# Spreading the high-half products of two V tiles between column sums, score products and the norm row

## The edit

Three edits.

TensorE: `v_high` now issues a single product, numbered n from 0 to 31 (tile n // 16, feature block n % 16 // 2, part n % 2), and these are placed one or two at a time: n = 0 to 4 after the last five column sums, four for each `dots` call (two after each of its products), two in each `rstd_row`; n = 25 to 31 follow in a row. The first waits until VectorE has copied `wi` out of bank 4, a new semaphore `wi_copied`; products of tile 0 wait for the low part of their own feature block instead of all eight.

ScalarE: the two query copies come ahead of the issue of the two swap DMAs, and the two DMAs trade places.

VectorE: the copy of `wi` raises the new semaphore instead of the chain's.

```diff
+                def v_high(n):
+
+                    t, k, part = n // (2 * KD), n % (2 * KD) // 2, n % 2
+                    if t == 0 and k % 4 == 0:
+                        pe.wait_ge(self.hi_done, G_VB + k // 4 + 1)
+                    if t == 0:
+                        pe.wait_ge(q["xa_lo"], k + 1)
+                    pe.matmul(self.ps[:, 4 + t, :], self.xa[:, part, k, t * P:(t + 1) * P],
+                              self.w_hi[SLOT_OF[G_VB + k // 4]][:, k % 4 * BANK:(k % 4 + 1) * BANK],
+                              start=k + part == 0, stop=False)
                 for t in range(NT):
                     ins = pe.matmul(self.ps[:, 5, t:t + 1], self.acc[0][:, t * P:(t + 1) * P], self.ones[:, 0:1],
                                     start=True, stop=True)
+                    if t == 3:
+                        pe.wait_ge(q["wi_copied"], 1)
+                    if t >= 3:
+                        v_high(t - 3)
                 ins.then_inc(q["col_ready"], 1)
...
-                def dots(i):
+                def dots(i, n):
...
                     for c in range(2):
                         ins = pe.matmul(self.ps[:, (0 if i % 2 else 6) + c, :], self.qi[rows, hd // 2, :],
                                         keys[rows, c * HALF:(c + 1) * HALF], start=True, stop=True)
-                    ins.then_inc(q["dots_ready"], 1)
+                        if c:
+                            ins.then_inc(q["dots_ready"], 1)
+                        v_high(n + 2 * c)
+                        v_high(n + 2 * c + 1)
...
+                        if t % 2:
+                            v_high(13 + 6 * half + t // 2)
                     ins.then_inc(q["row_ready"], 1)
...
-                dots(0)
-                dots(1)
+                dots(0, 5)
+                dots(1, 9)
                 pe.wait_ge(q["col_rstd"], 1)
                 rstd_row(0)
-                dots(2)
+                dots(2, 15)
                 rstd_row(1)
-                v_high(0, 0, 3)
-                dots(3)
-                v_high(0, 3, KD)
-                v_high(1, 0, KD)
+                dots(3, 21)
+                for n in range(25, 4 * KD):
+                    v_high(n)
...
                 act.activation(self.kika[:, :], self.banks(0), ACT.Copy).then_inc(q["kika_done"], 1)
-                act.wait_ge(q["kika_done"], 1)
-                act.dma_start(self.kaki[0:HD, :], self.kika[HD:P, :]).then_inc(q["kaki_landed"], 16)
-                act.dma_start(self.kaki[HD:P, :], self.kika[0:HD, :]).then_inc(q["kaki_landed"], 16)
                 for b in range(2):
                     act.activation(self.qi[:, b, :], self.ps[:, 2 + b, 0:P], ACT.Copy).then_inc(q["q_idx"], 1)
+                act.wait_ge(q["kika_done"], 1)
+                act.dma_start(self.kaki[HD:P, :], self.kika[0:HD, :]).then_inc(q["kaki_landed"], 16)
+                act.dma_start(self.kaki[0:HD, :], self.kika[HD:P, :]).then_inc(q["kaki_landed"], 16)
...
-                link(dve, dve.tensor_scalar(self.wi, self.ps[:, 4, 0:IDX_HEADS], WI_SCALE, None, ALU.mult))
+                dve.tensor_scalar(self.wi, self.ps[:, 4, 0:IDX_HEADS], WI_SCALE, None, ALU.mult).then_inc(q["wi_copied"], 1)
+                dve.wait_ge(q["wi_copied"], 1)
```

More of the change, by code:

```diff
@@ L238, in __init__ @@
         names = ("gT_landed vis_landed own_landed gain_landed const vis_ready score_ready idx_scaled xa_hi xa_lo squared "
-                 "idx_ready col_ready col_rstd ka_scaled row_ready row_copied kika_done kaki_landed q_idx dots_ready "
+                 "idx_ready col_ready col_rstd ka_scaled row_ready row_copied kika_done wi_copied kaki_landed q_idx dots_ready "
                  "relu_done scored v_ready v_copied v_hi v_lo va_copied va_hi va_lo ka_hi ka_lo ka_ready qa_hi qa_lo q_stacked q_copied kb_ready kb_copied "
```

## The program it belongs to

```
a    = rms_norm(h, g[0])
proj = a @ w_in_even[i]
qa, ka, va, qi, ki, wi, qb, kb, vb = split(proj)

# (A) sparse attention: an indexer scores all keys, the best 256 stay
dots  = einsum('bqhd,bsd->bqhs', qi, ki) * 64 ** -0.5      # 4 heads of 64
score = einsum('bqh,bqhs->bqs', wi, relu(dots))
idx   = top_k(score, 256)

# (B) stick-breaking attention on qb, kb, vb (8 heads of 64)
```

## Baseline

| | |
|---|---|
| median of three runs | 544.17 us |
| the profiled execution's own time | 549.37 us |
| its span on the slowest core (core 1) | 547.6 us |
| spans of all cores | 536.6 to 547.6 us |
| TensorE busy | 494.3 us, 90% of the span |
| VectorE busy | 452.9 us, 83% |
| ScalarE busy | 334.2 us, 61% |
| GpSimd busy | 115.6 us, 21% |
| mean granted clock of TensorE, by core | 0.910 to 0.955 |

### Profiler output for the unedited kernel

How to read it: one execution, slowest core, us unless ns; L and a number is a source line. 1 busy time by engine, 2 the same in 40 slices (tenths; PEclk the granted TensorE clock), 3 DMA queues, 4 the chain that set the end, 5 groups by cost and what they waited for, 6 DMA issues and landing times.

```text
span 547.6 us, 7405 instructions; the slowest of 8 cores (536.6 to 547.6 us)
## 1 busy us (share of the span) xinstructions
PE 494.3 (90%) x2900; PEld 254.3 (46%) x2900; DVE 452.9 (83%) x573; ACT 334.2 (61%) x355; POOL 115.6 (21%) x69
## 2 busy tenths in 40 slices
PE   5999999997999698977999999599967989999994
PEld 3544555843454366543444444344533543444442
DVE  3964999669778999877768986799999888999794
ACT  5851552563454689756457866588749476768841
POOL 5710595753132186103000000000004000000000
PEclk9967999998699889979789999798999898989898
DMA  8999164020220227883999999878979998899921
GB/s 240 331 288 304 44 202 150 2 87 1 78 77 1 78 78 224 285 290 125 241 342 315 330 333 348 284 278 290 333 242 329 340 361 279 288 330 338 345 81 38
DMA packets 19794, 122.53 MB, mean 224 GB/s; under 512 B 2480, under 2 KB 3632, under 8 KB 6320
## 3 DMA queue, kind: packets, MB, share of 16 engines
q1 hardware_dynamic: 19456, 121.54, 67.3%
q10 hardware_dynamic: 304, 0.53, 0.4%
HBM read 120.88 MB, written 0.52 MB: 222 GB/s over the span
## 4 chain that ended last, share of the span: by engine, by line
PE 57%; DVE 24%; DMA 7%; ACT 6%; issue 4%; SPq 2%; POOL 0%; ACTq 0%; DVEq 0%; POOLq 0%
DVE w_lo L297 11%; PE ps L330 11%; PE ps L331 10%; PE ps L332 10%; DMA w_stage<-weights 7%; ACT w_hi L291 3%; PE ps L633 2%; PE ps L728 2%; DVE cum L1315 2%; PE ps L701 2%; PE ps L337 2%; PE ps L339 2%; PE ps L338 2%; PE ps L609 2%; PE ps L613 2%
## 5 line engine op out<-in xcount | busy, mean ns | idle before, releaser
L297 DVE TENSOR_TENSOR w_lo<-w_stage,w_hi 128x2048 bf16<-128x2048 f32 (+1 forms) x91 | 206.6, 2307 | 21.1 <-ACT w_hi L291 21.0
L291 ACT ACTIVATE w_hi<-w_stage 128x2048 bf16<-128x2048 f32 (+1 forms) x101 | 187.4, 1892 | 13.4 <-DMA w_stage<-weights 13.3
L330 PE MATMUL ps<-w_hi,featT 128*128 128x512 bf16 x256 | 104.7, 409 | 1.7 <-issue 1.1
L331 PE MATMUL ps<-w_lo,featT 128*128 128x512 bf16 x256 | 104.6, 408 | 0.0
L332 PE MATMUL ps<-w_hi,featT 128*128 128x512 bf16 x256 | 104.3, 407 | 0.0
L297 POOL TENSOR_TENSOR w_lo<-w_stage,w_hi 128x2048 bf16<-128x2048 f32 x12 | 49.0, 4084 | 27.3 <-ACT w_hi L291 27.0
L523 POOL TENSOR_TENSOR gains<-gain,gain 128x1024 f32<-128x1024 f32 x3 | 7.1, 2358 | 184.7 <-DVE lo_tok L1508 158.9
L332 PEld LDWEIGHTS ps<-w_hi,featT 128*128 128x128 bf16 x256 | 26.6, 104 | 35.0 <-issue 16.4
L330 PEld LDWEIGHTS ps<-w_hi,featT 128*128 128x128 bf16 x256 | 26.5, 104 | 34.3 <-issue 14.5
L331 PEld LDWEIGHTS ps<-w_lo,featT 128*128 128x128 bf16 x256 | 26.5, 103 | 30.2 <-issue 13.0
L1255 DVE TENSOR_SCALAR_CACHE_REDUCE junk<-score,small 128x1024 bf16<-128x1024 f32 x31 | 39.6, 1278 | 1.0
(11 more groups left out here) (206 smaller groups left out, 902.4 us busy)
## 6 DMA issues: line engine op xcount, KB each, us to landing
w_stage<-weights SPq DMA_DIRECT2D x102, 1024.0 KB, 9.8
xT<-xT SPq DMA_DIRECT2D x8, 512.0 KB, 9.5
gain<-gains SPq DMA_DIRECT2D x7, 512.0 KB, 9.4
w_idx<-w_idx SPq DMA_DIRECT2D x8, 194.0 KB, 8.7
sw<-spatial_w SPq DMA_DIRECT2D x1, 1024.0 KB, 9.8
v_gain<-v_rows SPq DMA_DIRECT2D x1, 1024.0 KB, 12.5
v_bias<-v_rows SPq DMA_DIRECT2D x1, 1024.0 KB, 13.7
vis<-hidden SPq DMA_DIRECT2D x1, 512.0 KB, 19.9
```

The source lines that it names most:

```text
L291: eng.activation(hi, src, ACT.Copy).then_inc(self.hi_done, 1)
L297: eng.tensor_tensor(self.w_lo[SLOT_OF[g]][:, a:b], self.stage[STAGE_OF[g]][:, a:b], self.w_hi[SLOT_OF[g]][:, a:b], ALU.subtract).then_inc( ...
L330: pe.matmul(out, x_hi, hi, start=first, stop=False)
L331: pe.matmul(out, x_hi, lo, start=False, stop=False)
```

## Timing with the edit

New time over old: 0.9953, so close to no change.

The changed kernel took 541.13 us (median of 20 runs) against 544.34 us for the kernel before beside it: ratio 0.9953 [0.9933, 0.9974], a gain of 0.5%, about 2.6 us. The forecast was 539.3 us, a gain of 4.9. Three more comparisons on other chips gave 0.9916 [0.9885, 0.9948], 0.9931 [0.9903, 0.9960] and 0.9937 [0.9911, 0.9963]: 3.4 to 4.6 us. So the change is faster everywhere. The first comparison lies clearly short of the forecast ratio of 0.991; the intervals of the other three contain it or just reach it. Ratios here, and the means of spans further down, use only executions in which neither half of the chip was slowed. The measured time lies in the range of 535.5 to 545.5 and outside the forecast's own 537.0 to 540.5.

What follows compares the result with a forecast made beforehand. TensorE's slow-clock stretch from 30.6 to 47.7 us was taken to bound the kernel: full-clock end 46.3 plus 4.3 gives 50.6 against 55.5, gain 4.9, so 539.3 us; range 535.5 to 545.5, the forecast's own 537.0 to 540.5.

Steps and rivals of the forecast that it cites:

- One of the text's signs of being wrong: Query and key copies before the stick-breaking scores: the forecast is wrong if VectorE no longer waits for TensorE there.
- The work at 2.4 GHz ends at 46.3: Sums to last V product: 16.85 us of work from 29.45 at full clock, ending at 46.3 instead of 55.53.
- four `dots`: two took 6.87 at 1.2 GHz, so 1.71 each: Term for the four score calls at 2.4 GHz: 1.71 us each, 6.85 in all.
- The rise is 0.35 us into: Fourth `dots` of core 1 before: 2.06 us instead of 1.71, so clock back 2.9 us after the first V product.
- the no-fall rival: V products among the sums hold the clock; gain 7.5 us, then bound by swapped keys: 536.7 us; chance 0.12.
- the late-rise rival: One third of V products is too thin; 12 to 16 us slow, gain 3.2 to 0.9: 541.9 us; chance 0.18.
- the rival in which the clock does not care: Clock ignores what is executed, returns as late as before: 17.1 us slow, gain 0.7, 543.5 us; chance 0.06.
- I stretch the 0.9 to 2.9 us by three: Clock's rise after V products, a third of the mixed work: 2.6 to 8.7 us from 31.0 on.
- The slowest of eight cores counts: Reason for taking the upper end of the slow-time estimate: 8.6 us at 1.2 GHz in place of 17.1.
- L: Time at 1.2 GHz in the changed stretch, ending it L/2 later; 8.6 us taken, 4 to 11 as range, chance 0.52.
- The wait for swapped keys: Ahead of the third `dots`: TensorE would stand 1.7 us on core 1 at 2.4 GHz, nothing to 3 elsewhere.
- worth nothing alone: Query copies ahead of swap DMAs on ScalarE: TensorE is held until 31.6 anyway, so no gain; kept as cover.

Runs made afterwards that it cites:

- the second repeat: The changed kernel again, no edit, against the kernel before on another chip; yardstick for the next three experiments there: 0.9931 [0.9903, 0.9960].
- the first profile: First profiled execution of the changed kernel, against the kernel before; the comparison it belongs to gave 541.13 us against 544.34, 0.9953.
- the repeats: The changed kernel three more times, no edit, on three more chips against the kernel before: 0.9916, 0.9931 and 0.9937.
- the first repeat: The changed kernel again, no edit, against the kernel before on another chip: 0.9916 [0.9885, 0.9948].

## Review

### Why the prediction was right or wrong

**What bounds the kernel, and that the gain passes on: right.** The distance from the last V product to the stick-breaking scores is 62.06 us before and 62.07 after, VectorE still waits for TensorE at the key copies, and behind the scores the gain passes on one to one. One of the text's signs of being wrong did show: at the query copies VectorE does not wait any more. It costs nothing, as the keys come later.

**The work at 2.4 GHz ends at 46.3: too early by 1.8 us.** Core 2 of the changed kernel never fell, did not wait for keys and ended at 48.1. The term that failed is "four `dots`: two took 6.87 at 1.2 GHz, so 1.71 each". The 6.87 us hold 0.4 us at full clock (30.6 to 31.0), and a `dots` wholly at 1.2 GHz took 3.71, so 1.86 at full; the earlier trace rows had 1.98 for it in full clock already. Measured: 2 x 1.05 = 2.10 for the two score products, and 0.54, not 0.44, for the two V products behind each, where one kind follows the other. That is 3.18 instead of 2.59 a `dots`, 2.4 us for four; the sums with V products took 1.7 us instead of 2.1. "The rise is 0.35 us into" the fourth `dots` of core 1 came from the same price, and is near the truth by luck: 7.70 us at 0.98 from 47.70 on the earlier trace rows leave 0.3 us at half clock.

**The clock: that it decides was right; both steps of the estimate failed.** The text expected the fall "still on most cores" and took 8.6 us at 1.2 GHz for it. The early fall came on 8 of 32, and there it lasted 13.7 to 17.1 us, on some cores past the 45 us that the text named as a sign of being wrong (to 48.2 us on two cores of the second repeat). So on 19 cores the no-fall rival held, on the eight the late-rise rival, for two of them with the 17.1 us of the rival in which the clock does not care, and on the other five came a late fall that no rival had. "I stretch the 0.9 to 2.9 us by three" has no support: in the kernel before the clock rose 0.7 to 3.1 us behind the first V product, but its slow stretches lasted 13.7 or 17.1 us, the same as here with V products from the start. Whether they bring the rise about at all is therefore not shown; what is shown is that they prevent falls. The sum with the right terms holds roughly: core 6, which reached its first `dots` 0.5 us behind core 2, comes to 48.6 + 13.7 / 2 = 55.4, measured 54.8. A core that falls for 17.1 us gains nothing (two ended at 57.0 and 57.1, and before it was 55.2 to 57.9); one that does not fall gains some 7.5, the very bound that the prediction set for it.

**"The slowest of eight cores counts": right as a rule, wrong in use.** One value of L was taken for all. The cores are spread over two cases, and the time follows the worst: mean 5.4 to 5.8 us better, longest span 3.6 to 4.6. With the base corrected and L left at 8.6 the sum gives 544.17 - 3.1 = 541.1, the measured median. That is luck: no core had an L of 8.6, and the last V product, forecast near 50.6, came at 48.1 to 52.1 or at 54.8. That the time fell into the stated range is the range's width more than the sum.

**The wait for swapped keys: size right, its consequence missed.** Forecast 0 to 3 us, 1.7 on core 1; measured 0.22 to 1.22 in the first profile (core 1 1.09), up to 2.74 in the repeats. Not foreseen: behind such a wait the clock can fall on a core that was spared before, for 3.4 to 13.7 us, and that made core 0 of the first repeat the slowest of its run.

**The query edit "worth nothing alone": right** (1.0001). As cover it matters more than the text said, though no loss of time without it is shown: the estimate put the first `dots` at 30.6 "at the earliest", with issues of 0.5 to 0.6 us; one took 1.34.

**The norm chain later costs nothing: right**; no row product waited for it on core 1 or 6. **The start at 29.45** was 28.91 on core 1 and 30.09 on core 6.

### To carry to other kernels

If an engine's clock falls in a stretch of thin or float32 products, look for wide bf16 products that can be moved between them one at a time, and place a few just ahead of the fall, so that no idle time is left there; even useless ones can pay (1.3 us of them, for about 2.5 us of time here). When all cores run the program, count on how many of them the fall occurs and for how long, and price the slowest, not the mean. Fill every wait of that engine behind it, since a wait can cost a slow stretch of its own (filling it removed the late falls here, though what that is worth in time was not told from nothing); and take the price of an instruction from a row that is wholly at one clock, never from half of a mixed one.

### What the runs showed of the hardware

- TensorE at 1.2 GHz stayed there through 11.50 us of unbroken work at 0.51, a third of it bf16 products of 512 columns. Slow stretches that began at 29 to 39 us lasted 10.2 to 17.1 us, once 23.9, with such products among the work or without. In the kernel before, 2.4 GHz was back 0.7 to 3.1 us behind the first of them in a row.
- The same program falls on some cores and not on others: 8, 5 and 19 of 32 early, late and not at all. Idle time went with it: 0 of 30 fell early with less than 0.25 us of it among the sums, 20 of 42 with more; 0 of 47 fell late with a wait for the keys under 0.95 us, 13 of 21 with a longer one.
- A product of another kind in front costs time at full clock: 1.05 us for a float32 score product between bf16 ones (0.91 to 0.99 among its like: eight entries in 3.62 us, four in 1.98), 0.27 instead of 0.22 us for the bf16 ones.
- The issue of one DMA of 64 x 1024 on ScalarE took 0.51 to 1.87 us over the fourteen profiles.
- A clock of 0.81 through dense work came on two to four cores of a die, in the execution of the kernel before and in all four on one chip, and in none of the eight on two others. The part behind the stick-breaking scores took 417.9 to 425.4 us (mean 421.7) on the 80 cores without it there and 418.2 to 430.0 (mean 424.4) on the 32 with it.
